# A two-layer hybrid decoder trunk on one core: v rows given to VectorE and TensorE in turn, half of a gate pair's weights kept, and weights loaded in wider rows

### What does this kernel compute?

```python
for l in range(DEPTH):                       # DEPTH = 2
    h = rmsnorm(x, g_mix[l])
    proj = h @ w_in[l]                       # 1024 x 6176
    a_qkv, b_q, b_k, b_v, c_q, c_kv, c_kr, gates = split_in_proj(proj)
    ...                                      # y_a dilated, y_b differential, y_c latent attention
    g = jax.nn.sigmoid(gates.reshape(bsz, seq, 3, d))
    mix = (g[:, :, 0] * (y_a @ w_branch_a[l]) + g[:, :, 1] * (y_b @ w_branch_b[l])
           + g[:, :, 2] * (y_c @ w_branch_c[l]))
    x = x + mix @ w_out[l]
    h2 = rmsnorm(x, g_ffn[l])
    x = x + peer_ffn(h2, w_peer_q[l], peer_sub_keys[l], peer_u[l], peer_v[l])
return rmsnorm(x, g_final)

def peer_ffn(h, w_q, sub_keys, u, v_e):      # 8 heads x 16 picks = 128 picks for each token
    ...                                      # scores, two top-16 lists, the best 16 sums of pairs: idx, gate
    act = jax.nn.gelu(jnp.einsum('tkd,td->tk', u[idx], h), approximate=False)
    return jnp.einsum('tk,tkd->td', gate * act, v_e[idx])
```

### What was edited?

- Of the v rows, TensorE takes every second pick from 48 on (40 picks) in stages 0 to 2, and every fourth pick (32 picks) in the last stage. VectorE takes the rest in order, and its adds are also placed inside `route` (20 in each call with 4 heads). The loops over heads on VectorE are unrolled.
- Weights are loaded in 1 MB pieces. `aq`+`ak`, `bq`+`bk`, gate chunks 2+3 and 4+5 and the two halves of `w_out` are loaded side by side (rows of 3 or 4 KB), and each piece feeds two products that are open at once in two PSUM banks. The branches' weights come in column halves (2 KB rows). The buffers become 4 pieces and 2 kept ones, of the same total size; the kept pieces are the second half of gate pair 4+5, loaded once per layer and not once per stage.
- `final_norm(0)` is split and moved from before the last stage's dots to between its adds. The fills of VectorE in `dense_first` are shared out anew (12, 0, 34, 10 becomes 20, 12, 14, 10).

```diff
-W_SLOTS = 3
-W_EXTRA = 2
-W_WORDS = 4096
+W_CHUNKS = ([("c", (PC,), C_WIDTH), ("aqk", (AQR, AKR), 384), ("av", (AV,), 384), ("bqk", (BQR, BKR), BANK),
+             ("bv", (BV,), BANK), (("gate", 0), (G0,), BANK), (("gate", 1), (G1,), BANK),
+             (("gate", 2), (G2, G3), BANK), (("gate", 4), (G4, G5), BANK)]
+            + [(name, (BR0 + 2 * i, BR0 + 2 * i + 1), BANK) for i, name in enumerate(("wa", "wb", "wc"))]
+            + [("wo", (WO0, WO0 + 1), BANK), (("pq", 0), (PQR0,), BANK), (("pq", 1), (PQR0 + 2,), BANK)])
+W_SLOTS = 4
+W_KEPT = ((("gate", 4), 2), (("gate", 4), 3))
+W_EXTRA = RING // 2
+W_AHEAD = 2
+W_WORDS = 2048
...
-FILLS = ((0, 0, 0, 0, 0), (0, 8, 16, 16, 2), (12, 0, 34, 10, 2), (12, 0, 34, 10, 2))
+FILLS = ((0, 0, 0, 0, 0), (0, 8, 16, 16, 2), (20, 12, 14, 10, 2), (20, 12, 14, 10, 2))
-PE_HEADS = (3, 4)
-PE_PICKS = len(PE_HEADS) * TOPK
+PE_LIST = tuple(range(48, PICKS, 2))
+PE_LAST = tuple(range(1, PICKS, 4))
+IN_ROUTE = (2, 3, 3)
...
+            def load_piece(s, name, part):
+                n = s * NW + W_AT[name, part]
+                if (name, part) in W_KEPT and s % TILES:
+                    return
...
                     for j in lists:
                         noted(V.max_index(topi[:, j, 8:16], tops[:, j, 8:16], scores[:, j, :]))
+                    adds.part(IN_ROUTE[0])
...
                         noted(V.max_index(bestpos[:, h, 8:16], best[:, h, 8:16], c))
+                    adds.part(IN_ROUTE[1])
...
                     link(V.tensor_reduce(part[:, half, picks], c3, AX.X, ALU.add))
+                    adds.part(IN_ROUTE[2])
...
-            final_norm(0)
             dots = Retrieval(STAGES - 1, 0)
-            dots.heads(HEADS)
+            dots.rest()
             coefficients(STAGES - 1)
             adds = Retrieval(STAGES - 1, 1)
-            adds.part(TOPK)
-            adds.heads(PE_HEADS[0] - 1)
-            adds.over()
-            adds.heads(HEADS - 2 - PE_HEADS[-1])
-            adds.part(TOPK)
+            adds.part(40)
+            final_mean(0)
+            adds.part(44)
+            final_rows(0)
+            adds.rest()
             adds.sums()
-            final_norm(1)
+            final_mean(1)
+            final_rows(1)
...
+            def chunk_part(s, name, part):
+                uses, width, parts = USES_OF[name], WIDTH_OF[name], parts_of(name)
+                kc = KC // parts
+                w_arrived(s, name, part)
+                w = w_slot(s, name, part, kc, width * len(uses))
+                for i, use in enumerate(uses):
+                    bank = proj[bank_of(s, use)] if part else begin(s, use)
+                    for c in range(kc):
+                        k = part * kc + c
+                        last = nc.tensor.matmul(bank[:, 0:width], hT[:, k, :], w[:, c, i * width:(i + 1) * width],
+                                                start=(k == 0), stop=(k == KC - 1))
...
             def add_rows(s):
-                for j in range(PE_PICKS):
-                    slot = j % RING
+                for j, k in enumerate(pe_picks(s)):
+                    slot = k % RING
```

More of the change, by code:

```diff
@@ new lines, with parts_of @@
+BRANCHES = ("wa", "wb", "wc")
+USES_OF = {name: uses for name, uses, _ in W_CHUNKS}
+WIDTH_OF = {name: width for name, _, width in W_CHUNKS}
+def parts_of(name):
+    return 2 if name in BRANCHES else 2 * len(USES_OF[name])
+W_PIECES = [(name, part) for name, _, _ in W_CHUNKS for part in range(parts_of(name))]
+W_AT = {piece: i for i, piece in enumerate(W_PIECES)}
+PARTIAL = [(name, part) for name, part in W_PIECES if name not in BRANCHES and part < parts_of(name) - 1]
+NW = len(W_PIECES)
+RING = 8
@@ L81, in weight_slots @@
+W_SLOTS = 4
[3 more added lines that the diff above has]
+W_WORDS = 2048
 def weight_slots():
-    lasting = W_AT["wc"]
-    slots, fills, olds, last, turn = [], [], [], {}, 0
+    kept = {W_AT[piece]: W_SLOTS + i for i, piece in enumerate(W_KEPT)}
+    first, past = min(kept), max(kept)
+    ring = range(W_SLOTS + len(kept), W_SLOTS + len(kept) + W_EXTRA)
+    slots, fills, olds, last, count = [], [], [], {}, {}
     for n in range(STAGES * NW):
[L87 to L90, removed]
-        else:
-            slot, turn = turn % W_SLOTS, turn + 1
+        s, i = divmod(n, NW)
+        if i in kept:
+            slot = kept[i]
+            if s % TILES:
+                slots.append(slot)
+                fills.append(count[slot])
+                olds.append(None)
+                last[slot] = n
+                continue
+        elif n < W_AT["wc", 0]:
+            free = list(range(W_SLOTS)) + list(ring) + (list(kept.values()) if i < first else [])
+            slot = min(free, key=lambda z: last.get(z, -1))
+        elif s == 1 and i < W_AHEAD:
+            slot = ring[W_EXTRA - W_AHEAD + i]
+        else:
+            lent = s % TILES == 0 and s > 0 and i < first or s % TILES and i > past
+            slot = min(list(range(W_SLOTS)) + (list(kept.values()) if lent else []), key=lambda z: last.get(z, -1))
@@ L93, in weight_slots @@
         olds.append(last.get(slot))
         last[slot] = n
+        count[slot] = count.get(slot, 0) + 1
         slots.append(slot)
-        fills.append(slots.count(slot))
+        fills.append(count[slot])
     return slots, fills, olds
@@ L145, in trunk @@
         rows = sb("rows", [P, RING, D])
-        weights = sb("weights", [P, W_SLOTS, W_WORDS])
+        weights = sb("weights", [P, W_SLOTS + len(W_KEPT), W_WORDS])
         ident = sb("ident", [P, P])
@@ L264, in trunk @@
         gmix_in = sem("gmix_in")
-        w_in_sem = [sem(f"w_in{i}") for i in range(W_SLOTS + W_EXTRA)]
+        w_in_sem = [sem(f"w_in{i}") for i in range(W_SLOTS + len(W_KEPT) + W_EXTRA)]
         row_in = [sem(f"row_in{i}") for i in range(RING)]
@@ L312, in freed, with w_slot @@
             return (s * USES + use) // 2 + 1
-        def w_slot(s, name, kc, width):
-            slot = W_SLOT[s * NW + W_AT[name]]
-            if slot < W_SLOTS:
+        def w_slot(s, name, half, kc, width):
+            slot = W_SLOT[s * NW + W_AT[name, half]]
+            if slot < W_SLOTS + len(W_KEPT):
                 whole = weights[:, slot, :]
@@ L320, in w_slot @@
                 n = W_WORDS // D
-                whole = rows[:, (slot - W_SLOTS) * n:(slot - W_SLOTS + 1) * n, :].rearrange("p r d -> p (r d)")
+                whole = rows[:, (slot - W_SLOTS - len(W_KEPT)) * n:(slot - W_SLOTS - len(W_KEPT) + 1) * n, :].rearrange("p r d -> p (r d)")
             return whole[:, 0:kc * width].rearrange("p (c n) -> p c n", c=kc)
@@ L326, in row_step, with divmod_ring, pe_picks, pe_rows @@
             return (s * 2 + phase) * PICKS + k
[L328 to L335, removed]
+        def divmod_ring(step):
+            return step % RING, step // RING + 1
+        def pe_picks(s):
+            return PE_LAST if s == STAGES - 1 else PE_LIST
+        def pe_rows(s):
+            return sum(len(pe_picks(j)) for j in range(s))
+        def dve_picks(s, phase):
+            return [k for k in range(PICKS) if not (phase and k in pe_picks(s))]
+        def dve_rows(s, phase):
+            return 2 * PICKS * s - pe_rows(s) + phase * PICKS
         block = ctx.enter_context(nc.Block())
@@ L370, in load_weights @@
-            def load_weights(s, name):
-                n = s * NW + W_AT[name]
+                    w, at = {"gate": (w_in, COL_GATE), "pq": (w_pq, 0)}[kind]
+                    at += i * BANK
+                n = WIDTH_OF[name] * len(USES_OF[name])
+                kc = KC // parts_of(name)
+                return w[l].rearrange("(c p) n -> p c n", p=P)[:, part * kc:(part + 1) * kc, at:at + n]
+            def load_piece(s, name, part):
+                n = s * NW + W_AT[name, part]
+                if (name, part) in W_KEPT and s % TILES:
+                    return
@@ L372, in load_weights @@
                 old = W_OLD[n]
                 if old is not None:
-                    sp.wait_ge(proj_ready.sem, proj_ready.at(old // NW, W_CHUNKS[old % NW][1]))
-                src = source(s // TILES, name)
-                sp.dma_start(w_slot(s, name, src.shape[1], src.shape[2]), src).then_inc(w_in_sem[W_SLOT[n]], 16)
+                    (was, piece), t = W_PIECES[old % NW], old // NW
+                    if was in BRANCHES:
+                        sp.wait_ge(proj_ready.sem, proj_ready.at(t, USES_OF[was][piece]))
+                    elif piece == parts_of(was) - 1:
+                        sp.wait_ge(proj_ready.sem, proj_ready.at(t, USES_OF[was][-1]))
+                    else:
+                        sp.wait_ge(part_used.sem, part_used.at(t, PARTIAL.index((was, piece))))
@@ L379, in _, with load_weights @@
+                src = source(s // TILES, name, part)
+                sp.dma_start(w_slot(s, name, part, src.shape[1], src.shape[2]), src).then_inc(w_in_sem[W_SLOT[n]], 16)
+            def load_weights(s, name):
+                for part in range(parts_of(name)):
+                    load_piece(s, name, part)
```

(92 more changed lines are left out.)

97 lines of the change are left out of this document (33 added, 64 removed).

### Where does the old version spend its time?

One profiled execution on the slowest core, in us unless ns is written; L12 is line 12 of the kernel. 1 busy time (PEld: TensorE's weight loads), 2 busy tenths in 40 slices (PEclk: granted clock), 3 DMA queues, 4 the chain that ended last, 5 costly groups with the idle time before them and its releaser, 6 DMA issues.

```text
span 1935.3 us, 11185 instructions
## 1 busy us (share of the span) xinstructions
PE 998.5 (52%) x2670; PEld 487.5 (25%) x2670; DVE 1498.9 (77%) x2816; ACT 240.0 (12%) x531; POOL 974.3 (50%) x1028
## 2 busy tenths in 40 slices
PE   7988843755693184554587068373769100000650
PEld 3443421332341142222243033132324000000320
DVE  1133997998799946888889956798889889999358
ACT  2231101121020011012021011012112010000100
POOL 0000345655546634555546635555545657776564
PEclk9989876777797597675789578686779655555775
DMA  9945899999999999999998999999998989999997
GB/s 332 338 181 187 320 352 400 406 409 377 401 384 356 344 390 401 405 409 382 402 391 316 388 353 401 405 407 406 368 363 280 377 332 410 410 410 384 344 342 289
DMA packets 229487, 704.07 MB, mean 364 GB/s; under 512 B 18401, under 2 KB 37649, under 8 KB 229427
## 3 DMA queue, kind: packets, MB, share of 16 engines
q0 software_dynamic: 147456, 536.94, 72.1%
q1 hardware_dynamic: 81971, 166.46, 23.4%
HBM read 702.00 MB, written 1.32 MB: 363 GB/s over the span
## 4 chain that ended last, share of the span: by engine, by line
DVE 46%; DMA 27%; PE 17%; issue 6%; POOL 1%; ACT 1%; DVEq 1%; SPq 0%
DVE acc L672 19%; DMA rows<-peer_u,index 18%; DVE rows L662 14%; PE proj L1122 8%; DMA rows<-peer_v,index 7%; PE psT L1316 3%; PE psO L1316 3%; DMA weights<-w_in 2%; PE proj L1144 1%; POOL rows L451 1%; DVE gates L1036 1%; DVE gates L1034 1%; DVE gates L1037 1%; DVE topi L990 1%; DVE topi L983 1%
## 5 line engine op out<-in xcount | busy, mean ns | idle before, releaser
L451 POOL DMA_INDIRECT rows<-peer_u,index x512 | 482.5, 942 | 592.6 <-DVE rows L662 319.9
L662 DVE SCALAR_TENSOR_TENSOR rows<-rows,acc 128x1024 f32<-128x1024 f32 x512 | 611.3, 1218 | 88.7 <-DMA rows<-peer_u,index 81.3
L451 POOL DMA_INDIRECT rows<-peer_v,index x512 | 491.6, 960 | 350.9 <-DVE acc L672 198.9
L672 DVE SCALAR_TENSOR_TENSOR acc<-rows,coef,acc 128x1024 f32<-128x1024 f32 x376 | 484.4, 1288 | 126.3 <-DMA rows<-peer_v,index 88.6
L1122 PE MATMUL proj<-weights,hT 128*128 128x512 f32 (+2 forms) x768 | 357.8, 627 | 40.8 <-DMA weights<-w_in 31.0
L1316 PE MATMUL psT<-rows,attention 128*128 128x512 f32 x256 | 132.9, 601 | 301.6 <-DMA rows<-peer_v,index 299.9
L1122 PEld LDWEIGHTS proj<-weights,hT 128*128 128x128 f32 x768 | 160.1, 213 | 222.8 <-issue 162.8
L1316 PEld LDWEIGHTS psT<-rows,attention 128*128 128x128 f32 x256 | 48.8, 192 | 362.8 <-issue 362.8
L1144 PE MATMUL proj<-weights,hT 128*128 128x512 f32 x240 | 137.9, 728 | 0.0
L1316 PE MATMUL psO<-rows,attention 128*128 128x512 f32 x256 | 131.7, 596 | 0.0
L1114 PE MATMUL proj<-ident,hrow 128*128 128x128 f32 x64 | 14.0, 374 | 171.4 <-DVE hrow L757 150.1
(11 more groups left out here) (177 smaller groups left out, 916.4 us busy)
## 6 DMA issues: line engine op xcount, KB each, us to landing
weights<-w_in SPq DMA_DIRECT2D x33, 2048.0 KB, 19.4
weights<-w_in SPq DMA_DIRECT2D x11, 1536.0 KB, 15.7
weights<-w_out SPq DMA_DIRECT2D x8, 2048.0 KB, 19.2
weights<-w_pq SPq DMA_DIRECT2D x8, 2048.0 KB, 26.0
rows<-peer_u,index POOLq DMA_INDIRECT x512, 8.7
rows<-peer_v,index POOLq DMA_INDIRECT x512, 6.6
rows<-w_in SPq DMA_DIRECT2D x3, 2048.0 KB, 17.6
weights<-w_c SPq DMA_DIRECT2D x4, 1536.0 KB, 11.7
```

The source lines that it names most:

```text
L451: pool.indirect_dma_start(rows[:, k % RING, :], None, (peer_u, peer_v)[phase], bass.IndirectOffsetOnAxis(ap=index[:, s % 2, k:k + 1], axis ...
L662: V.scalar_tensor_tensor(out=rows[:, slot, :], in0=rows[:, slot, :], scalar=1.0, in1=acc[:, :], op0=ALU.mult, op1=ALU.mult, accum_out=acts ...
L672: V.scalar_tensor_tensor(out=after, in0=rows[:, slot, :], scalar=coef[:, bass.ds(k, 1)], in1=before, op0=ALU.mult, op1=ALU.add).then_inc(r ...
```

### How fast was the old version?

| what | value |
|---|---|
| median of 3 runs | 1936.42 us (1934.76 to 1940.58) |
| profiled execution, own time | 1937.15 us |
| its span | 1935.3 us |
| PE, DVE, ACT, POOL busy | 52%, 77%, 12%, 50% |
| moved by DMA | 704.07 MB, mean 364 GB/s |
| gathers (q0) | 536.94 MB, 72.1% of 16 engines' span |
| weights and the rest (q1) | 166.46 MB, 23.4% of 16 engines' span |
| chain that ended last | DVE 46%, DMA 27%, PE 17%, issue 6% |

### Faster or slower?

New time over old: 0.9761, so faster.

The kernel after takes 1891.93 us (median of 4 runs, 1889.63 to 1892.69) against 1938.12 us for the kernel before, run beside it. The ratio is 0.9761, with a 95% interval of 0.9742 to 0.978: 46 us, or 2.4%, faster. That lies outside the predicted range of 1825 to 1885 us, and it is about half of the 85 us that were forecast.

What follows compares the result with a forecast made beforehand. The prediction took DMA to bound most of the kernel. Its terms, 45 + 22 + 10 + 8 = 85 us, brought 1936 us to about 1851 us, in a range of 1825 to 1885.

Steps and rivals of the forecast that it cites:

- the right sign: Whole kernel: the change makes it faster, chance 0.94, against 0.03 for the same and 0.03 for slower.
- a 20 us hole in the transfers: Route of three stages: 55 us at 257 GB/s lose 20 us each; adds in turn regain 15, three times: 45 us.
- The last stage's adds: Last stage's v rows: taken in turn, 190 us shrink to 165 us of DMA; 25 less 3, saving 22 us.
- The kept pieces: Weight loads: keeping pieces moves 4.2 MB less, saving 10 us.
- its rival: TensorE's projections: smaller buffers and two held banks stall them 25 us or more a stage; about 1950 us, slower at 0.03.
- Longer rows: Weight loads: net 60 MB leave short rows at 359 GB/s; 20 us if all rose to 407, 8 counted.

### Why the forecast of 1851 us had the right sign and twice the gain

**The main cause of the measured gain is that VectorE and TensorE take v rows in turn.** With that undone in the first three retrievals alone the kernel took 1909.1 us, and undone in the last alone 1907.5 us, against 1891.9 us with both and 1938.1 before. That is 17 and 16 us of the 46. In the last retrieval only the order differs. In the first three, undoing it also took TensorE's share from 40 rows back to 32 and gave VectorE 8 adds more in each (busy 119 to 120 us in a route phase and not 109 to 111); how the 17 us divide between order and split was not separated. The kept weights account for 8 (1900.3 us when they were loaded again), and rows of 3 and 4 KB for about 4 to 5, not clear of noise (1896.5 us with short rows).

**The step that failed: a 20 us hole in the transfers, taken from one route phase and counted three times.** The prediction read a window of 55 us at 257 GB/s and a DMA share of 0.74 in stage 3's route phase (from v row 48 to the next retrieval's first u row), and said "three stages have one". It hoped for 15 us from each, 45 in all. The same window of stages 1 and 2 has a share of 0.97 at 364 GB/s and 0.94 at 339; by the prediction's own sum these lose 6 and 9 us and not 20. The whole route phases before the change had DMA shares of 0.99, 0.97 and 0.89. In stages 1 and 2 the next stage's weights flow while v rows wait, and only stage 3 has no next stage. The phases became 3.3, 6.9 and 7.6 us shorter; with VectorE's and TensorE's rows of these stages put back as they were, 2.2, 5.3 and 7.0 us of that were lost. So the term of 45 us measured 17 when undone. The page before had said as much in its slices: one route slice at 280 GB/s, the third, and none below 316 in the two before it. Even in the third the count of 15 was too high for this change. The hole has two parts, and the change fills only the second. For 13 us the ring stands still because its oldest row is TensorE's first and TensorE is still at the projections for the retrieval. That wait was 12.3 us before and 13.1 us after. With TensorE's list begun 8 picks later it fell to 1.7 us and the phase from 124.8 to 117.4 us, 15 us less than the 132.4 before; yet the kernel took 1892.3 us, the same, as the retrievals' u rows took longer by as much.

**The last stage's adds: the mechanism right, the size 4 to 6 us too large.** The forecast was that 96 adds of VectorE and 32 rows of TensorE, one behind the other, would shrink to 165 us in turn, bound by the transfers. They took 167.7 us from the first gather to the last, or 1.32 us a row, at 397 GB/s. But they had taken 185.4 us by the same measure; the prediction's 190 us also held what follows the last row. The term was 22 us and measured 17.7 in the trace and 16 when undone.

**The kept pieces: the bytes right, the price left out.** 4.2 MB less were to bring 10 us; loading them again cost 8. But the two pieces come out of the same 6 MB that prefetch lived on. With nothing kept and six pieces in the ring the kernel took 1894.1 us, only 2 to 4 us more than with two kept and four in the ring. The prediction named smaller buffers and two products open at once as its rival and priced them at 25 us or more a stage; the shorter ring costs about 5 to 6 us in all, by the two variants that load the same bytes (1900.3 us with four pieces in the ring, 1894.1 with six). This is probably also why the 128 u rows beside stage 1 took 231 us before and after. With everything loaded they took 235.7 us beside a ring of four and 231.7 beside a ring of six: about 5 us of bytes saved, and 4 of earlier loading lost. What the open products cost was not measured by itself.

**Longer rows: over-sized, 8 us against 4 to 5.** The prediction took 359 GB/s at a share of 0.98 for the rate of short rows, 12% below the 407 GB/s of gathers. That window was a mixture: 13 gathers of 0.524 MB, in rows of 4 KB, are half of its 12.9 MB. Per MB, the weights' queue held an engine for 43.5 us before and 43.1 after, and for 44.9 with the wide pieces in short rows; the gathers with their 4 KB rows for 0.721 x 1935.3 x 16 / 536.94 = 41.6 us. By the length of the row, the queue's packets of 4096 bytes took 40.6 us a MB and those of 2048 bytes 43.7, 7% more. On 76 MB that is 76 x 3.1 / 16 = 15 us of all 16 engines, an estimate from these figures, of which only 4 to 5 us appeared in the kernel's time; why no more did is not shown. The Trainium skill, "DMA: Bandwidth & Descriptors", section Specifications, puts the smallest transfer for full rate at 512 B; a rule by which rows of 2 and 4 KB should move alike. In the kernel's time the runs don't surely separate the difference from nothing, but in the engines' time per MB the traces show one, 43.7 against 40.6 us, and the measurement decides.

**What the sum missed.** The first 16 u rows of the last retrieval took 22.2 us and not 28.5; the prediction gave this nothing. With the v rows of the first three retrievals taken as before they took 25.4 us, so 3.2 of the 6.3 us belong to the main cause; the other 3.1 are as long as the first tile's final norm, which took VectorE 3.1 us ahead of the dots and no longer stands there, though it was not moved back by itself. The start took 207.7 us in the profiled execution and not 203.2, but variants with the same start took 204.3 to 208.0, so that most of these 4.5 us can't be told from scatter. Added up, the terms were 45, 22, 10 and 8 us. What undoing them costs is 17, 16, 8 and 5 us, together 46, the measured gain; that undone parts add up so well is partly luck, as the ring's depth, the final norm, VectorE's new fills and the open products lie outside them.

### What carries over to other kernels?

A hole in the gathers is worth little where other transfers already flow in it: measure each repetition of a phase by itself, and treat the last one, which has no successor to prefetch for, as a case of its own. Where two engines drain one ring in order, give them rows in turn and not in runs. Letting the list of the engine that comes late begin late took away a wait of 13 us here, but gave the kernel no time, so such a step has to be tried as a whole. Memory taken from a prefetch ring to keep data has a price; compare with the same memory left in the ring.

### What did the hardware show that was not expected?

- A DMA share of 0.97 to 1.03 goes with rates from 362 to 410 GB/s in these traces: 374 GB/s at 0.99 in a route phase, 410 at 1.03 with u rows alone. The share says that packets are under way, not that the rate is at its limit; so a share of 0.97 shows that little time lies idle, not that no byte more could flow.
- Packets of 2048 bytes held a DMA engine about 7% longer per MB than packets of 4096 bytes on the same queue (43.7 against 40.6 us), mostly with gathers of 4 KB rows running beside them. With 76 MB more in short rows the whole queue took 4% longer per MB (44.9 against 43.1 us) and the kernel 4 to 5 us of 1892.
- TensorE at a granted clock of 0.98 in the route phases (0.80 before) probably gained nothing in itself: it had the same two products per row and waited for rows (28.7 us of waits for v rows in the third phase).
